# Hybrid decoder layer on eight cores: token rows normalised six blocks ahead, DMA transposes as separate steps, input scalings spread over two token blocks

### What is the reference?

```python
mod = (jax.nn.silu(c) @ w_ada[l] + b_ada[l])[:, None, :]      # (B,1,6D)
sh1, sc1, g1, sh2, sc2, g2 = jnp.split(mod, 6, axis=-1)
h = rmsnorm(x, pre_norm_mix[l]) * (1.0 + sc1) + sh1
z = h @ w_in[l]                                             # (B,S,IN_COLS)
cq, ckv, kpe, rq, rk, rv, rg = jnp.split(z, offsets, axis=-1)
...
mix = jnp.concatenate([y_mla, y_ret], axis=-1) @ w_out[l]    # (B,S,D)
x = x + g1 * rmsnorm(mix, post_norm_mix[l])
...
f = (jax.nn.silu(h @ w_gate[l]) * (h @ w_up[l])) @ w_down[l]
x = x + g2 * rmsnorm(f, post_norm_ffn[l])
```

### What was edited?

Rows are normalised (`xq`, `xs`) six token blocks ahead instead of five. The transpose, with the load of x behind it, becomes a step of its own, `xt`, and is issued in the pattern (5 and 6 ahead), (6 ahead), (none), (5 ahead) over the four token blocks of a superblock, so that the fourth transpose of a superblock is issued at the end of the second token block of the one before it. The scalings `hs` are placed four in the third token block and four in the fourth, instead of eight in the fourth. In the steps ahead of the loop every `xs` below block 8 is followed by its `xt`, and block 9 is normalised there too. No instruction's operands change.

```diff
-         ("hs", 1, 6), ("hs", 1, 7), ("xq", 8), ("xs", 8)]
+         ("hs", 1, 6), ("hs", 1, 7), ("xq", 8), ("xs", 8), ("xt", 8), ("xq", 9), ("xs", 9)]
+    p = [u for s in p for u in ([s, ("xt", s[1])] if s[0] == "xs" and s[1] < 8 else [s])]
     for t in range(4, NTB):
-        hs = [("hs", t // 4 + 1, c) for c in range(8)] if t % 4 == 3 and t < NTB - 1 else []
-        p += [("z", t, 0), ("z", t, 1)] + hs[0:2] + [("lat", t - 1), ("n", t), ("z", t, 2)] + hs[2:4] + [("yn", t - 3), ("v", t - 1)]
+        hs = [("hs", t // 4 + 1, t % 4 * 4 - 8 + c) for c in range(4)] if t % 4 > 1 and t < NTB - 4 else []
+        p += [("z", t, 0), ("z", t, 1)] + hs[0:1] + [("lat", t - 1), ("n", t), ("z", t, 2)] + hs[1:2] + [("yn", t - 3), ("v", t - 1)]
         if t in ADA_AT:
             p.append(("ada", ADA_AT[t]))
...
-        p += [("z", t, 3)] + hs[4:6]
-        if t + 5 < NTB:
-            p.append(("xq", t + 5))
-        p += [("ra", t - 2), ("z", t, 4)] + hs[6:8]
-        if t + 5 < NTB:
-            p.append(("xs", t + 5))
+        p += [("z", t, 3)] + hs[2:3]
+        if t + 6 < NTB:
+            p.append(("xq", t + 6))
+        p += [("ra", t - 2), ("z", t, 4)] + hs[3:4]
+        if t + 6 < NTB:
+            p.append(("xs", t + 6))
+        p += [("xt", t + i) for i in ((5, 6), (6,), (), (5,))[t % 4] if t + i < NTB]
         p += [("rb", t - 2), ("sg", t), ("gs", t - 2)]
...
 def sp_steps(sp, m, G, dr, plan):
     for kind, *a in plan:
-        if kind == "xs":
+        if kind == "xt":
             t, = a
             sb, j = t // 4, t % 4
             sp.wait_ge(*G["xn"].at(t))
```

### Where does the old version spend its time?

The page is one execution under the profiler, slowest core; times in us unless marked ns, Lnnn a source line. Parts: engine busy times, 40 slices in busy tenths (PEclk is TensorE's granted clock), DMA queues, the critical chain, the costliest instruction groups (busy, mean ns, idle before and its releaser), DMA issues.

```text
span 2058.7 us, 38515 instructions; the slowest of 8 cores (2039.3 to 2058.7 us)
## 1 busy us (share of the span) xinstructions
PE 1874.2 (91%) x13056; PEld 942.1 (46%) x13056; DVE 803.5 (39%) x1908; ACT 990.8 (48%) x1616; POOL 525.9 (26%) x799
## 2 busy tenths in 40 slices
PE   1778888888989999998878999999999999999997
PEld 1344544444555555554444444444444444444443
DVE  3355656565533436465566422222121222222121
ACT  4456655548999999988763112122121212121111
POOL 3345555451201212223333311020202011020202
PEclk9989999988999999999989999999999999999999
DMA  9755675421214343556554622121211212130201
GB/s 268 151 123 125 142 143 133 125 71 43 81 55 93 96 94 106 135 117 169 148 166 162 195 92 73 41 93 42 96 48 67 65 54 82 33 101 21 82 0 62
DMA packets 125319, 205.56 MB, mean 100 GB/s; under 512 B 71576, under 2 KB 84376, under 8 KB 121368
## 3 DMA queue, kind: packets, MB, share of 16 engines
q1 hardware_dynamic: 119480, 162.92, 26.7%
q0 software_dynamic: 5648, 40.18, 9.7%
HBM read 170.61 MB, written 54.53 MB: 109 GB/s over the span
## 4 chain that ended last, share of the span: by engine, by line
PE 75%; ACT 9%; DMA 6%; issue 4%; DVE 3%; POOL 1%; SPq 1%; ACTq 0%; POOLq 0%; DVEq 0%
PE banks L108 74%; ACT PT L114 7%; DMA wadab<-w_ada 2%; DMA hT<-xn 1%; PE banks L111 1%; DMA waf<-w_ada 1%; DMA W<-w 1%; DMA xa<-x_scr 1%; ACT yn L114 1%; SPq L143 1%; DVE PT L117 1%; DVE mixt L125 0%; ACT xn L114 0%; POOL gs L117 0%; DVE bs L134 0%
## 5 line engine op out<-in xcount | busy, mean ns | idle before, releaser
L114 ACT ACTIVATE PT<-banks 128x1024 bf16<-128x1024 f32 (+4 forms) x648 | 527.7, 864 | 65.4 <-PE banks L108 59.1
L108 PE MATMUL banks<-Q,KT 96*128 96x512 bf16 (+3 forms) x1152 | 339.8, 366 | 33.9 <-ACT PT L114 25.4
L114 ACT ACTIVATE sgt<-banks 128x512 bf16<-128x512 f32 x176 | 105.1, 597 | 476.6 <-PE banks L108 473.4
L108 PE MATMUL banks<-h2T,Wg 128*128 128x512 bf16 x1408 | 334.0, 380 | 0.1
L108 PE MATMUL banks<-h2T,Wu 128*128 128x512 bf16 x1408 | 332.6, 379 | 0.0
L108 PE MATMUL banks<-Wd,h1T 128*128 128x512 bf16 x1408 | 305.2, 379 | 8.5 <-DVE h1T L117 8.5
L108 PE MATMUL banks<-W,hT 128*128 128x512 bf16 (+2 forms) x1280 | 271.1, 362 | 21.4 <-ACT hT L114 12.2
L117 DVE TENSOR_TENSOR h1T<-banks,sgt 128x512 bf16<-128x512 f32 x176 | 121.8, 692 | 427.6 <-PE banks L108 426.2
L108 PEld LDWEIGHTS banks<-V,PT 128*128 128x128 bf16 x4224 | 213.1, 98 | 143.5 <-issue 26.0
L108 PE MATMUL banks<-V,PT 128*128 128x65 bf16 x4224 | 236.4, 194 | 11.4 <-DVE PT L117 11.2
L108 PEld LDWEIGHTS banks<-Wd,h1T 128*128 128x128 bf16 x1408 | 137.2, 98 | 176.4 <-issue 12.2
(11 more groups left out here) (169 smaller groups left out, 1862.5 us busy)
## 6 DMA issues: line engine op xcount, KB each, us to landing
xt<-x SPq DMA_DIRECT2D x64, 512.0 KB, 4.7
x_scr<-xt SPq DMA_DIRECT2D x32, 512.0 KB, 3.1
xa<-x_scr SPq DMA_DIRECT2D x32, 512.0 KB, 3.6
xb<-x_scr SPq DMA_DIRECT2D x32, 512.0 KB, 3.6
out<-xb SPq DMA_DIRECT2D x32, 512.0 KB, 2.6
waf<-w_ada SPq DMA_DIRECT2D x4, 2048.0 KB, 24.8
wadab<-w_ada POOLq DMA_DIRECT2D x8, 1024.0 KB, 12.8
wdb_scr<-wd POOLq DMA_DIRECT2D x5, 1024.0 KB, 10.9
```

Source lines behind the costliest of these rows:

```text
L108: return self.e.matmul(out, lhsT=lhsT, rhs=rhs, start=start, stop=stop, **kw)
L114: return self.e.activation(out=out, in_=in_, func=func, **kw)
```

### How fast was the old version?

| what | value |
|---|---|
| time, median of 3 runs | 2060.24 us (2053.28 to 2061.75) |
| the profiled execution: its time, its span | 2060.26 us, 2058.7 us (slowest core, core 4) |
| spans of the eight cores | 2039.3 to 2058.7 us |
| busy, share of the span | PE 91%, ACT 48%, DVE 39%, POOL 26% |
| share of the chain that ended last | PE 75%, ACT 9%, DMA 6% (of it hT<-xn 1%), issue 4% |

### What did the forecast say?

TensorE was taken to bound the input projection. About 21 us at boundaries plus 3 us of clock, less 3 us for slices and 1 us for row operations, gave 20 us off: 2040 us, range 2030 to 2053.

### Did it help?

The edit hardly moved the run time (-0.32%).

The changed kernel takes 0.9968 of the time before, 95% interval 0.9953 to 0.9983: 6.6 us faster on 2060.24 us, about a third of the 20 us that were forecast.

A forecast was written before the change was run, and what follows sets the result against it.

The forecast's parts named there:

- What bounds it and where: Input projection: TensorE is the bound, idle 24.6 us at six superblock boundaries while ScalarE and VectorE stand still for the fourth transpose.
- The forecast of about 21 us at the boundaries: Six superblock boundaries: of 24.6 us of TensorE idle time, 0.5 us stays at each, a gain of about 21 us.
- one token block earlier, more than the longest wait: Fourth transpose of a superblock: issued about 10 us earlier, which is more than the longest wait of 5.4 us.
- something that TensorE waits for: w_ada weight slices: TensorE already waits 8.3 us in three places; two more slices should come late, costing about 3 us.
- The row operations ahead of the loop: Ahead of the projection loop: two extra row operations cost about 1 us.
- The granted clock at the last boundary: Clock 0.85 at 383 to 406 us; some 3 us of slower clock behind the idle time come back.
- What follows the projection: After the projection: nothing later gives the 20 us back, as attention starts when the projection ends.
- The rival: ScalarE's work chain sets the boundary stall; row passes and loads move it into every token block, 0.3 us each: about 2066 us; slower 0.04.

### Why was the prediction wrong in size?

The main cause: the change moves the scalings together with the transposes, so the first scaling still comes right behind the fourth transpose of its superblock (four token blocks of 128 rows), and in the new place three of the six such transposes are issued some 7 us behind a 1 MB load of a w_ada slice. The token blocks that end a superblock became 16.3 us shorter, the ones ahead of them 10.7 us longer, and the kernel only 6.6 us faster. With the eight scalings left in the last token block of the superblock and only the transposes sent early, the kernel was 14 us faster than before; with the three loads cut in both kernels, the change was worth about 18 us, near the 20 us forecast. What VectorE and ScalarE waited for transposes on core 4 fell with the loads cut from 29.6 to 7.8 us, but with the loads in place only from 32.4 to 28.7 us.

- **What bounds it and where: right.** TensorE bounds the projection, and it lost its time at the ends of the superblocks, to VectorE and ScalarE standing still for a DMA transpose with all later work queued behind. When that wait was wholly removed, as in the kernel with only the transposes early, token blocks 4 to 31 fell from 333.8 to 315.9 us, by 17.9 us. The forecast of about 21 us at the boundaries was a fair size for what could be had there, though that kernel's time fell by 14 us only.
- **The step that failed: "one token block earlier, more than the longest wait".** The transpose goes out about 10 us earlier, but so does the first scaling, from the fourth token block to the third. What counts is the distance between the two, against the time that the transfer takes where it now lies. It was 3.1 to 6.1 us before the change and 3.1 to 10.1 us after; at the three boundaries without a slice it fell to 3.1 to 3.3 us, at the three with one it rose to 4.3 to 10.1 us. The edit of the schedule showed the first half of this: the transposes' last issue moved from the end of the third block to the end of the second, and the first scaling from the start of the fourth to the start of the third. With the scalings alone put back, the distance was 11.2 us or more and both waits were zero.
- **Missed: what else the transposes meet.** Slices are used in token blocks 14, 18 and 22, each the third of its superblock, and loaded in the block ahead of it, where the fourth transpose now is. On core 0 the slice for block 22 was issued at 305.5 us, the transpose at 312.6 us, and its data were used at 322.2 us. The prediction saw the slices as something that TensorE waits for, 8.3 us and about 3 us more; that direct wait stayed 8.3 us on core 4, where it is longest, and rose from 3.3 to 4.4 us in the mean of the eight cores. The harm came through the transposes: with the loads cut, the third token blocks lost only 3.1 us to the change instead of 10.7 us. No run separates late transposes from the slices' own lateness in these 7.6 us, and both have the same load as their cause. An estimate comes from the kernel with only the transposes early, which keeps the loads and waits for no transpose (one profile of each): its third blocks took 1.9 us more than those before, so some 5.7 of the 7.6 us go with the late transposes.
- **Why the change gains at all.** The standstill now has two scalings of each engine in its token block and a whole block of other work before TensorE needs the result; at the three places without a slice load the third blocks (6, 10 and 26) went from 9.9 us, the length of a block with nothing in its way, to 10.7, 10.8 and 11.0 us, where the fourth blocks had stood 2 to 7 us above 9.9 us before. That last 1 us is hardly the wait that VectorE keeps there: in the kernel with only the transposes early, where nothing waits for one, the blocks with scalings take 10.6 to 11.0 us too. The largest single gain is the last boundary: block 27 went from 16.8 to 10.5 us. In the kernel before, the transpose that it waits for was issued behind six loads of `ckTb` on SyncE (what these loads cost it was not tested by themselves):

```profile
385.23 0.32 SPq L143 DMA_DIRECT2D yg_scr<-yo  x1
385.71 2.71 SPq L143 DMA_DIRECT2D ckTb<-ck_scr  x6
388.52 1.84 SPq L146 DMA_TRANSPOSE hT<-xn  x1
```

  These are in token block 26, and in the changed kernel the transpose was issued a block ahead of them.
- **The small terms.** The row operations ahead of the loop cost 0.8 us (token block 4: 20.5 to 21.3 us), as foreseen. The granted clock at the last boundary rose from a mean of 0.80 (386 to 403 us) to 1.00 (382 to 393 us), as foreseen; what it is worth by itself was not measured.
- **What follows the projection.** The last token block's tanh comes 5.3 us earlier (434.4 to 429.1 us, mean of eight cores), and the kernel is 6.6 us faster: within the interval nothing was given back later, as foreseen. In the kernel with only the transposes early the tanh comes 18.2 us earlier and the kernel gained 14 us (10 to 18 us by its interval), so some of a larger gain may be given back; that stays open.
- **The rival.** That ScalarE's own work sets the stall was held to be the way to a slower kernel. As the main cause it is refuted: with the transposes early, all eight scalings in one token block and the row passes in every one, the last blocks of the superblocks took 64.5 us, less than the 67.6 us of the change and the 83.9 us before.

### What carries over to other kernels?

When a producer is moved earlier, look for its consumer in the same edit: a consumer that moves along gets no larger distance, and then the wait depends on how long the transfer takes in its new place. So list what else is under way there; a 1 MB load issued 7 us ahead turned 3 us from issue to use into 4 to 10 us. Leaving the consumer where it was gave a distance of 11 us or more here, and neither VectorE nor ScalarE waited any more, with the loads in place. Where an engine works in order, this case speaks for putting a step that waits for a transfer late, rather than where it balances the load.

### What did the runs show of the hardware?

A DMA transpose of one 128x1024 bf16 tile landed in about 3.1 us at the quickest places, and 4.3 to 10.1 us passed from its issue to the first use where a 1 MB load from GpSimd's queue had been issued some 7 us before; with that load cut to 16 of 4096 columns it was 3.1 to 4.1 us at the same places. The two were issued by different engines. The Trainium skill, "DMA: Bandwidth & Descriptors", section "Queues, rings and completion order", says that each of the 16 DMA engines takes turns between the queues that have work for it, packet by packet. The runs with cut loads agree with that in so far as a transfer on one queue slows one on another; they do not show the turns themselves. The issue of the transpose on SyncE also took longer there, 2.55 us against 1.23 us with the loads cut (core 0, token block 21).
